# Expert lookup with weighing of the first rows moved ahead of the later queries

## What was changed

The order of TensorE's, ScalarE's and VectorE's work in the lookup is changed, and SIDE has three heads (2, 3, 4) instead of four: head 5's query weights come through the ring. Query 5 moves from before round 0 to between the second and third group of round 0, queries 6 and 7 to the same place in rounds 1 and 2; scores 3 to 7 come after the first group of rounds 0 to 4. VectorE divides the gate of round n after the round's first four dots, where it was done among the last eight dots of the round before (for round 0, ahead of its dots). The order of PSUM banks follows.

```diff
--- before.py
+++ after.py
@@ -63,7 +63,7 @@
 HB = PH * TB
 GROUP = 4
 PICKS = HB * TOPK
-SIDE = (2, 3, 4, 5)
+SIDE = (2, 3, 4)
 
 
 BATCHES = (TILES + 1) // 2
@@ -199,13 +199,13 @@
 def query_unit(l, h, b=0):
 
 
-    return UNIT_OF["pq", l] + ((0, 2)[b] if h == 0 else (3, 6, 7, 9, 10, 12, 14)[h - 1])
+    return UNIT_OF["pq", l] + ((0, 2)[b] if h == 0 else (3, 6, 7, 9, 11, 13, 15)[h - 1])
 
 
 def keys_unit(l, h, b=0):
 
 
-    return UNIT_OF["pq", l] + ((1, 4)[b] if h == 0 else (5, 8, 11, 13, 15, 16, 17)[h - 1])
+    return UNIT_OF["pq", l] + ((1, 4)[b] if h == 0 else (5, 8, 10, 12, 14, 16, 17)[h - 1])
 
 
 def groups(n):
@@ -574,7 +574,7 @@
                     if l < DEPTH and 0 <= at < 2:
 
                         sp.wait_ge(m_ready, l + 1)
-                        for i in range(2 * at, 2 * at + 2):
+                        for i in range(2 * at, min(2 * at + 2, len(SIDE))):
                             sp.dma_start(side_slot(SIDE[i]), side[l, i]).then_inc(side_landed[i], 16)
                     load(n)
                 done = end
@@ -1017,20 +1017,18 @@
                 queries_of(l, 3)
                 scores_of(l, 2)
                 queries_of(l, 4)
-                queries_of(l, 5)
                 for n in range(HB):
                     weigh(l, n, 0)
-                    if n == 0:
-                        scores_of(l, 3)
-                    if n + 6 < PH:
-                        queries_of(l, n + 6)
-                    if n + 4 < PH:
-                        scores_of(l, n + 4)
+                    if n + 3 < PH:
+                        scores_of(l, n + 3)
                     if n + 3 == PH:
                         u = UNIT_OF["h1", l]
                         for c in range(2):
                             transposes(u + c, [hT[:, 4 * c + i, P:T] for i in range(4)])
-                    for g in range(1, len(groups(n))):
+                    weigh(l, n, 1)
+                    if n + 5 < PH:
+                        queries_of(l, n + 5)
+                    for g in range(2, len(groups(n))):
                         weigh(l, n, g)
                     if n == PH:
                         picked(l, 0)
@@ -1487,13 +1485,11 @@
                     weights(n, 0)
                     if n == 0:
                         take_queries(4)
-                        take_queries(5)
-                        take_scores(3)
-                    if n + 6 < PH:
-                        take_queries(n + 6)
-                    if n + 4 < PH:
-                        take_scores(n + 4)
+                    if n + 3 < PH:
+                        take_scores(n + 3)
                     weights(n, 1)
+                    if n + 5 < PH:
+                        take_queries(n + 5)
                     if n == PH:
                         take_picked(0)
                     if n + 1 < HB:
@@ -1994,15 +1990,13 @@
             def peer(l):
                 best(l, 0)
                 best(l, 1)
-                gate_of(l, 0)
                 for n in range(HB):
-                    dots_of(l, n, 0, 8)
+                    dots_of(l, n, 0, 4)
+                    gate_of(l, n)
+                    dots_of(l, n, 4, 8)
                     if n + 2 < HB:
                         best(l, n + 2)
-                    dots_of(l, n, 8, 12)
-                    if n + 1 < HB:
-                        gate_of(l, n + 1)
-                    dots_of(l, n, 12, TOPK)
+                    dots_of(l, n, 8, TOPK)
                     if n == PH + 1:
                         take_picked(l, 0)
```

## What the kernel has to compute

```python
def peer_ffn(h, w_pq, sub_keys, expert_down, expert_up):
    ...
    def block(t):                                   # 128 tokens
        q = (t @ w_pq).reshape(T, 8, 2, 128)        # a query per head and half
        s = jnp.einsum('thpk,hpnk->thpn', q, sub_keys)
        top_s, top_i = lax.top_k(s, 16)
        cand_s = top_s[:, :, 0, :, None] + top_s[:, :, 1, None, :]
        cand_i = top_i[:, :, 0, :, None] * 128 + top_i[:, :, 1, None, :]
        best_s, best_pos = lax.top_k(cand_s.reshape(T, 8, 256), 16)
        experts = jnp.take_along_axis(cand_i.reshape(T, 8, 256), best_pos, axis=-1)
        gate = jax.nn.softmax(best_s, axis=-1)
        u = expert_down[experts]
        act = jax.nn.gelu(jnp.einsum('td,thkd->thk', t, u), approximate=False)
        vv = expert_up[experts]
        return jnp.einsum('thk,thkd->td', gate * act, vv)
```

## Baseline

| | before |
|---|---|
| median of 3 runs | 2781.35 us (2776.57 to 2789.58) |
| time of the profiled execution | 2791.36 us |
| its span in the trace | 2789.6 us |
| granted TensorE clock, share of full speed | 0.928 |
| TensorE busy | 2356.4 us (84%) |
| VectorE busy | 1232.2 us (44%) |
| ScalarE busy | 662.4 us (24%) |
| GpSimd busy | 657.1 us (24%) |
| software DMA queue | 835.96 MB, 72.5% of 16 engines' span |
| hardware DMA queue | 96.75 MB, 9.0% |

### Its profile

How to read it: one execution, slowest core, us unless ns; L and a number is a source line. 1 busy time by engine, 2 the same in 40 slices (tenths; PEclk the granted TensorE clock), 3 DMA queues, 4 the chain that set the end, 5 groups by cost and what they waited for, 6 DMA issues and landing times.

```text
span 2789.6 us, 25669 instructions
## 1 busy us (share of the span) xinstructions
PE 2356.4 (84%) x9276; PEld 1240.1 (44%) x9276; DVE 1232.2 (44%) x2873; ACT 662.4 (24%) x1860; POOL 657.1 (24%) x831
## 2 busy tenths in 40 slices
PE   7899877778788989977877787987998989789988
PEld 3676433333333577433333333446443456644433
DVE  1336666776664325667667755553200022330001
ACT  1213232333233122333223333111111123111111
POOL 1103333333332102433433332101222000122200
PEclk9999999998889989999999989987999999899999
DMA  9749999999997647999999997863799235669980
GB/s 366 305 151 365 422 421 421 421 421 421 421 422 315 273 196 316 386 421 421 421 422 421 421 421 329 329 263 136 324 421 421 115 121 213 254 280 421 421 339 16
DMA packets 130127, 934.35 MB, mean 335 GB/s; under 512 B 14289, under 2 KB 16337, under 8 KB 16593
## 3 DMA queue, kind: packets, MB, share of 16 engines
q0 software_dynamic: 114768, 835.96, 72.5%
q1 hardware_dynamic: 15232, 96.75, 9.0%
HBM read 1070.02 MB, written 1.05 MB: 384 GB/s over the span
## 4 chain that ended last, share of the span: by engine, by line
PE 47%; DMA 31%; DVE 16%; ACT 4%; issue 2%; SPq 0%; DVEq 0%; POOL 0%; ACTq 0%; POOLq 0%
PE units L738 12%; PE units L1222 12%; PE accs L992 11%; DMA arena<-rows,idx 11%; DMA wide<-rows,idx 8%; DMA wide<-experts 5%; DMA ring<-stream 4%; DVE wide L1974 3%; DVE arena L1974 2%; PE units L753 2%; DMA arena<-experts 2%; PE units L1187 2%; PE accs L1270 2%; ACT arena L1461 1%; PE accs L821 1%
## 5 line engine op out<-in xcount | busy, mean ns | idle before, releaser
L992 PE MATMUL accs<-wide,arena 128*128 128x512 f32 x1040 | 515.8, 651 | 147.0 <-ACT arena L1461 146.8
L992 PE MATMUL accs<-arena 128*128 128x512 f32 x1008 | 481.4, 632 | 96.5 <-ACT arena L1461 96.3
L992 PEld LDWEIGHTS accs<-wide,arena 128*128 128x128 f32 x1040 | 211.2, 208 | 437.7 <-issue 250.4
L1222 PE MATMUL units<-wide,arena 128*64 128x512 f32 (+1 forms) x1728 | 372.4, 601 | 26.2 <-DMA wide<-experts 21.2
L647 POOL DMA_INDIRECT wide<-rows,idx x260 | 245.7, 945 | 607.7 <-PE accs L992 419.6
L992 PEld LDWEIGHTS accs<-arena 128*128 128x128 f32 x1008 | 201.9, 203 | 371.1 <-issue 247.4
L647 POOL DMA_INDIRECT arena<-rows,idx x252 | 238.3, 946 | 361.7 <-PE accs L992 325.4
L738 PE MATMUL units<-arena,ring 128*128 128x256 f32 (+1 forms) x1344 | 300.4, 386 | 27.3 <-ACT arena L1351 14.0
L1324 ACT ACTIVATE arena<-units 128x512 f32<-128x512 f32 (+1 forms) x186 | 106.5, 575 | 841.5 <-PE units L738 300.8
L738 PEld LDWEIGHTS units<-arena,ring 128*128 128x128 f32 x1344 | 256.8, 200 | 72.4 <-issue 36.6
L1222 PE MATMUL units<-arena 128*64 128x512 f32 (+1 forms) x960 | 235.4, 594 | 17.1 <-DMA arena<-experts 10.9
(11 more groups left out here) (317 smaller groups left out, 2158.3 us busy)
## 6 DMA issues: line engine op xcount, KB each, us to landing
wide<-experts POOLq DMA_DIRECT2D x123, 1024.0 KB, 18.4
wide<-experts SPq DMA_DIRECT2D x93, 1024.0 KB
wide<-ada POOLq DMA_DIRECT2D x88, 1024.0 KB, 10.2
arena<-experts POOLq DMA_DIRECT2D x69, 1024.0 KB, 20.3
ring<-stream SPq DMA_DIRECT2D x62, 1024.0 KB, 6.5
arena<-experts SPq DMA_DIRECT2D x51, 1024.0 KB
arena<-side SPq DMA_DIRECT2D x8, 1024.0 KB, 8.3
wide<-ada SPq DMA_DIRECT2D x7, 1024.0 KB, 13.4
```

Of the source, the lines that this page charges most:

```text
L992: ins = mm(o[:, half * 512:(half + 1) * 512], diag[:, i % (2 * GROUP), :], row_slot(PICKS * l + i)[:, D + half * 512:D + (half + 1) * 512] ...
L1222: ins = mm(o[j * n:(j + 1) * n, :], act[:, j * n:(j + 1) * n], exp_slot(l, i)[:, c * 512:(c + 1) * 512], start=start, stop=stop, skip_grou ...
```

## A guess before measuring

Row transfers were taken to bound the lookups, with TensorE hidden behind them. Closing the holes gains 15.4 us, less 5 us for moved weights: net 10 to 11 of 2781, so 2770.5 us, between 2763 and 2780.

## Measured

New time over old: 1.0069, so slower.

The kernel became slower: 2798.29 us against 2780.07 us (medians of 20 runs each; 2785.49 to 2807.00 against 2767.29 to 2790.16), a ratio of 1.0069 with a 95% interval of 1.0058 to 1.0081. The profiled execution of after took 2798.40 us, its median; that of before took 2791.36 us, 11 us over its median.

| kernel | first lookup | second lookup | sum | holes in the transfers |
|---|---|---|---|---|
| before | 207.6 to 850.4: 642.8 us | 1064.2 to 1703.5: 639.3 us | 1282.1 | 8.4 + 7.6 us |
| after | 204.5 to 853.8: 649.3 us | 1061.3 to 1710.0: 648.7 us | 1298.0 | 15.1 + 15.3 us |

A forecast was written before the change was run, and what follows sets the result against it.

The forecast's parts named there:

- the third group of rows: In the lookup's first round: weighed from about 258 us, after one query, following the second four rows from about 244.
- transfers set the pace: In the two lookup stages: each 1 MB row costs about 2.5 us of transfer, and TensorE work hides behind it.
- a hole that moves to later rounds: Rival, in the lookups: spread queries starve the gathers one round later, added MB remains, about 2786 us; no separate chance given.
- The holes of the kernel before: Near each lookup's start, transfers stood still for 7.8 and 7.6 us; the new TensorE order closes both, gaining 15.4 us.
- moved megabyte: One query's weights per lookup, 1 MB, enter the ring inside it: 2.5 us each, 5 us together lost.
- The first two weighings: At the lookup's start: four rows weighed from about 233 us, the next four from about 244.
- Dividing the gates after four dots: In the lookup: first dots run during ScalarE's exponentials; pays only through earlier weighings, elsewhere hidden by transfers; no separate size.

## Afterwards

### Why the prediction was wrong

**The main cause.** The kernel became 18.2 us slower because on ScalarE the copy of query n + 5 out of PSUM stands ahead of the third group's weights. The weights then wait for a query that TensorE runs just before the weighing that needs them. TensorE stands still for 5.93 us after the query in each of rounds 0, 1 and 2 of both lookups. With that copy alone moved behind the third group's weights, and all else of the change kept, the kernel took 2769.41 us where the changed one took 2798.29 and the kernel before, beside it, 2778.95: ratio to before 0.9967 (0.9952 to 0.9982) in place of 1.0069. So the copy's place cost 28.9 us, and the rest of the change gave back about 10.

**The step that failed.** The forecast put the third group of rows at about 258 us, "after one query": the second weighing from 244, and after it 6.9 us of weighing and 6.9 us of query, with no wait between. (For the second group it seems to have counted the wait of 2.8 us behind a score: 233 + 6.9 + 0.9 + 2.8 gives 243.6.) That takes for granted that ScalarE has the third group's weights ready while the query runs. The diff says otherwise: `take_queries(n + 5)` comes before `weights(n, 2)` in ScalarE's list, and the trace has them in that order. The third weighing began at 262.74 us, in a trace whose lookup started 3.1 us earlier than in the one that the forecast counted from: 58.2 us after the first gather instead of 50.4. Of the 7.8 us, 5.9 are the wait, and the second weighing took 8.8 us instead of 6.9. The Trainium skill, PSUM — Partial Sum Buffer, in Engine vs sequencer instructions, says that ScalarE's queue is strictly first in, first out; the trace agrees, with ScalarE idle for 15.89 us ahead of the copy, though VectorE had the fourth of the third group's dots done at 246.1 us, 10.8 us before the copy began.

**What the wait is made of.** In ScalarE's timeline: the copy 0.60 us, a table load of 1.28 and the next round's exponential 0.3, a second table load of 1.28 back to the Gelu's table, the Gelu 0.20, four scalings 0.85, four scaled identities 1.2, and gaps of some hundredths. In round 0 before the change the exponential and the table loads did not sit between a query and a weighing; there the score followed the query at once, and only its copy stood ahead of the second group's weights, a wait of 2.83 us. The exponential and its two loads are 2.9 of the 5.9 us; what putting them alone ahead of the copy would give was not run.

**The clock behind the wait.** Behind the wait of 5.93 us the granted clock is 0.50 of full speed for 4.3 us (262.7 to 267 us), which is 1.2 GHz, and 0.84 in the next 5. With the copy moved, the same stretches are granted 1.00. The 48 matmuls of the weighings behind the wait take 23.75 us in the changed kernel and 20.60 us with the copy moved; behind the next two waits of 5.93 us they take 23.92 and 22.31 us. That is 5.9 + 3.15, about 9 us in round 0, of which 1.7 us come back: the second weighing of round 1 took 8.7 us with the copy moved, at 0.66 of the clock, and 7.0 us in the changed kernel, at 1.00. The rounds differ by 7.4 us.

**Why it came out as lost transfer time.** The forecast said that transfers set the pace and that TensorE hides behind them; this held only where a round of 16 rows took TensorE no longer than the transfers, about 40 us. From the third weighing of round 0 to that of round 1 the changed kernel took 47.45 us. With the copy moved the same stretch took 40.1 us. GpSimd, which issues a gather when a row has been weighed, stood waiting for weighings for 388.4 us in the first lookup, against 374.0 us with the copy moved. Each slow round left a hole: 15.1 and 15.3 us of transfer time per lookup, against 8.4 and 7.6 before, and none that the windows show with the copy moved. The forecast named a hole that moves to later rounds as its way to the slower side, with 2786 us; it had the right place but the wrong reason and too small a size: with the queries spread just as far and only ScalarE's copy moved, the holes are gone.

**What was right.** The holes of the kernel before could be closed, and for about what the forecast said: 15.4 us from the holes less 5 us for two moved megabytes. With the copy moved, the lookups are 11.2 us shorter than before the change (1270.9 against 1282.1 us), and the medians 9.5 us apart; the forecast had been 10 to 11. The first two weighings came 25.8 and 36.6 us after the first gather, where about 25.4 and 36.4 had been counted. Dividing the gates after four dots was rightly taken for a small matter: with the division put back as before, the changed kernel's lookups were 3.3 and 3.6 us longer, but its time was 2794.41 us (four runs, ratio 1.0076), which shows no loss against 2798.29.

**What stays open.** How much of the old holes came from the order of work, as the forecast had it, is not settled. With head 5's weights alone sent through the ring and all orders as before, the holes shrank from 8.4 and 7.6 us to 3.4 and 3.5 us. A megabyte moved into each lookup can fill about 2.5 us of a hole; the rest fits the clock, which no run varies by itself: the 64 matmuls behind the same wait of 2.83 us took 27.73 us in both lookups there, and 30.71 and 30.80 us in the kernel before, whose start was granted 0.50 of full speed. The forecast read its holes from that one trace, of an execution 11 us over the median, so that its 10 to 11 us agree with the 9.5 measured may be luck in part. The price of the moved megabyte, 2.5 us per lookup in the forecast, isn't shown by itself either: with the copy moved, holes of 16.0 us vanished and the lookups shrank by 11.2, which leaves 4.8 us for two; with the weights alone moved, holes of 9.1 us vanished and the lookups shrank by 6.4, which leaves 2.7. In the kernel's time it was no loss that can be seen there (ratio 0.9989, 0.9972 to 1.0006).

### What to carry to other kernels

When work is reordered on one engine, write the lists of all engines that feed it side by side, and for each item ask which earlier item of the same list may block it: here a copy that had time to spare stood ahead of weights that had none. Adding up the durations of the engine on the chain gives its time only if its feeders are free to run ahead. Nor is the sum of its waits the measure: the kernel before waited 21.5 us for ScalarE between 200 and 400 us, the changed one 29.1, and the one with the copy moved 20.1; what counted was whether the row transfers ran dry behind them. With the copy ahead of the weights the reordering lost 0.7%, and with it behind them it gained 0.3%.

### What the hardware showed that was not expected

- After a wait of 5.93 us TensorE was granted 0.50 of its full clock for the next 4.3 us and 0.84 for 5 us more; after a wait of 2.83 us it was granted 0.57 for 4 us (241 to 245 us). The groups behind these waits took 23.75 and 8.83 us, where 20.60 us (48 matmuls with the copy moved) and 6.87 us (16 matmuls in the kernel before) are full speed. But the same wait does not always bring this: behind the next two waits of 2.83 us in the changed kernel 16 matmuls took 7.13 us, and behind a wait of 2.83 us, with like work before it, 64 matmuls took 30.71 us in the kernel before and 27.73 us with three side heads.
- A table load on ScalarE took 1.28 us, and the next activation began 0.01 us after it. The Trainium skill, ScalarE: Activation LUTs, in What ACT_TABLE_LOAD costs, gives about 1283 ns for the load, which the trace confirms, and about 1380 ns of drain beside it; no such drain shows here, since from the end of the copy at 257.50 us to the exponential at 258.81 us it is 1.31 us in all.
